# Attention in a two-layer token backbone: scores queued earlier, probabilities turned by a product with a scaled identity

## Chip, cores and metric

The kernel runs on one core of a Trainium2 chip. The metric is the device time of one execution in microseconds. Three runs of the kernel before gave 4651.62, 4655.35 and 4656.76 us; their median is 4655.35 us.

## What is computed

Two layers over 256 context and 512 latent tokens, all in float32. Each layer projects the normalised tokens, runs four groups of four heads side by side (latent attention "mla", sliding-window attention "swa", neighbourhood attention "na", and a retention scan), projects back, and then applies an expert network that gathers 128 rows of two tables for each token. The change touches only the three softmax attentions. In the reference each of them is

```python
s = einsum("bhqd,bhkd->bhqk", q, k) * scale        # + mask or bias
p = softmax_f32(s)                                 # exp(s - max) / sum
o = einsum("bhqk,bhkd->bhqd", p, v)
```

A query block has 128 rows. Its keys are 768 wide in mla, 512 or 640 in swa (256 of context and two or three blocks of the band), 512 in na, and 256 for the context's own queries, which only layer 1 has.

## The kernel before

One program is written out by hand for each engine, with semaphores between them. The work of a softmax attention is a list of items, one for each query block and head (`attention_items`, L143); the first layer has 24 items for each kind of attention, 8 of them narrow context items, and the second has 16, so there are 120. Two neighbouring items form a pair, and their values are multiplied together.

The function `attention(kind)` stands once in the program of each of three engines, each time as a loop over i:

- PE (L722 to L829): in loop i it queues the scores of item i (`scores`, L737, for mla; `both_scores`, L754, for the pair i, i+1 in swa and na, in even loops only), then the turn of item i-2 (`turn`, L774: one transpose of 128 x 128 for each 128 keys, L780), then in even loops the values of the pair i/2-2 (`values`, L801, L809). In layer 1 some even loops end with a part of the next modulation vectors (`late_parts`, L608, products at L616), which has nothing to do with the attention.
- DVE (L1725 to L1765): in round i, once item i's scores are there, the mask or bias (L1739, L1741, L1745), the row maximum (L1746), its negative (L1748, L1750); then the reciprocal of item i-1's sum (L1758); then the copy of item i-2's turned probabilities out of their PSUM banks (L1765).
- ACT (L1301 to L1342): in round i the exponential of item i with its row sum (L1328, for swa also the sink's at L1326); then the scaling of item i-1's probabilities by the reciprocal of their sum, in place (L1335); in odd rounds the scaled copy of a pair's output to yT (L1316).

What waits for what, by semaphore: DVE's round i waits for `a_s` (scores of i), ACT's exponential for `a_nm` (negative maximum), ACT's scaling for `a_r` (reciprocal), PE's turn for `a_no` (scaled) and `a_pt` (the turned banks copied out), DVE's copy for `a_t` (turned), PE's values for `a_pt`. A new item's scores overwrite a PSUM bank, so they wait for `a_exp`, the exponential that last read it.

`score_banks` (L286) tells which of four banks an item's scores take: two of them where the item is wider than 512 or the kind is mla, so two items fit; otherwise one, so four items fit. `banks_free_at` (L293) gives how many exponentials must be done before a pair may be written. In the kernel before it sets only the value waited for, not the place in the queue.

Of the kernel before, what the change touches and what calls it, by code (L numbers as in the profile page):

```python
# [12 lines left out]
ACT = mybir.ActivationFunctionType  # L13
AX = mybir.AxisListType.X

P = 128
# [18 lines left out]
CH = 512  # L35
# [246 lines left out]
def width(spans):  # L282
    return sum(w for _, w in spans)
# [12 lines left out]
    return max([j + 1 for j in range(i) if mine & set(range(*score_banks(kind, j, items[j][2])))], default=0)  # L296


def build(nc, a, out):
    ctx = ExitStack()  # L300
    with ctx:
# [5 lines left out]
        def S(name):  # L307

            if name not in sems:
                sems[name] = ctx.enter_context(nc.semaphore(name))  # L310
            return sems[name]
# [6 lines left out]
        ident = sb("ident", [P, P])  # L318
# [18 lines left out]
        def view(at, shape, dt=None):  # L337

            n = int(np.prod(shape))
            assert at + n <= X_WORDS, (at, shape)  # L340
            v = X[:, at:at + n]
            if dt is not None:
                v = v.bitcast(dt)
            if len(shape) == 2:
                v = v.rearrange("p (a b) -> p a b", b=shape[1])
            elif len(shape) == 3:
                v = v.rearrange("p (a b c) -> p a b c", b=shape[1], c=shape[2])
            elif len(shape) == 4:
                v = v.rearrange("p (a b c d) -> p a b c d", b=shape[1], c=shape[2], d=shape[3])
            return v  # L350

        K = 256
# [12 lines left out]
        pr = view(75 * K, [2, TOK]); pT = view(81 * K, [2, TOK])  # L365
        prow = view(87 * K, [3, CH]); qrow = view(78 * K, [TILES, 384]); ckjunk = view(93 * K, [P])
        pr3 = view(75 * K, [3, TOK]); pT4 = view(84 * K, [4, TOK])
        ckvT = view(63 * K, [TOK]); kr_cols = ckvT[0:32, :]; ckv = view(66 * K, [TILES, P])

        rq = view(0, [2, TOK]); rk = view(6 * K, [2, TOK]); rkr = view(12 * K, [TILES, GW])  # L370
# [166 lines left out]
        def _(pe):  # L537
# [38 lines left out]
            for L in range(LAYERS):  # L576
# [145 lines left out]
                def attention(kind):  # L722
# [14 lines left out]
                    def scores(i):  # L737
                        t, h, spans = items[i]
                        if i >= 2:
                            pe.wait_ge(S("a_exp"), ab + i - 1)  # L740
                        q, k = ops(t, h)
                        q = q[:, t * P:(t + 1) * P]
                        at = 0
                        for first, w in spans:
                            done = 0
                            while done < w:
                                c = min(w - done, 512 - at % 512)
                                m = pe.matmul(ps[:, 2 * (i % 2) + at // 512, at % 512:at % 512 + c], q,
                                              k[:, first + done:first + done + c], start=True, stop=True)
                                done += c  # L750
                                at += c
                        m.then_inc(S("a_s"), 1)

                    def both_scores(i):  # L754

                        free = banks_free_at(kind, items, i)
                        if free:
                            pe.wait_ge(S("a_exp"), ab + free)
                        t, spans = items[i][0], items[i][2]
                        at = 0  # L760
                        for first, w in spans:
                            done = 0
                            while done < w:
                                c = min(w - done, CH - at % CH)
                                for e in range(2):
                                    q, k = ops(t, items[i + e][1])
                                    m = pe.matmul(ps[:, score_banks(kind, i + e, spans)[0] + at // CH, at % CH:at % CH + c], q[:, t * P:(t + 1) * P],  # L767
                                                  k[:, first + done:first + done + c], start=True, stop=True)
                                    if (first, w) == spans[-1] and done + c == w:
                                        m.then_inc(S("a_s"), 1)  # L770
                                done += c
                                at += c

                    def turn(i):  # L774
                        w = width(items[i][2])
                        pe.wait_ge(S("a_no"), ab + i + 1)
                        if i >= 1:
                            pe.wait_ge(S("a_pt"), ab + i)
                        for b in range(w // P):
                            m = pe.transpose(ps[:, 4 + b // 4, (b % 4) * P:(b % 4 + 1) * P],  # L780
                                             pr3[:, i % 3, b * P:(b + 1) * P], ident[:, :])
                        m.then_inc(S("a_t"), 1)

                    def value_rows(i):
# [16 lines left out]
                    def values(p):  # L801
# [8 lines left out]
                                              start=(b == 0), stop=(b == last))  # L810
                        m.then_inc(S("a_o"), 1)

                    for i in range(N + 4):
                        if i < N and kind == "mla":
                            scores(i)
                        if i < N and kind != "mla" and i % 2 == 0:
                            both_scores(i)
                        if 2 <= i <= N + 1:
                            turn(i - 2)
                        p = i // 2 - 2  # L820
                        if i >= 4 and i % 2 == 0:
                            values(p)
                            if L < LAST and p in MOD_PAIRS[kind]:
                                late_parts(kind, MOD_PAIRS[kind].index(p))
                            if L < LAST and p - 1 == MOD_PAIRS[kind][-1]:
                                late_sum(kind)
# [306 lines left out]
        def _(act):  # L1133
# [13 lines left out]
            for L in range(LAYERS):  # L1147
# [153 lines left out]
                def attention(kind):  # L1301
                    ab = att_base(kind, L)
                    items = attention_items(kind, L)
                    N = len(items)

                    def y_out(p):
                        act.wait_ge(S("a_o"), ab // 2 + p + 1)
                        t = items[2 * p][0]
                        kb = {"mla": 0, "swa": 2, "na": 4}[kind] + p % 2
                        src = ps[:, 7, 0:P]  # L1310
                        dst = yT[:, kb, t * P:(t + 1) * P]
                        if kind == "na" and t >= CT:
                            s0 = 2 * (t - CT)
                            dst = yT[:, kb, NCTX:TOK].rearrange("p (r s c) -> p s r c", r=ROWS, c=8)[:, s0:s0 + 2]
                            src = src.rearrange("p (s r c) -> p s r c", s=2, c=8)
                        nc.scalar.activation(dst, src, ACT.Copy, scale=beta[:, kb:kb + 1]).then_inc(S("a_ye"), 1)  # L1316

                    for i in range(N + 4):
                        if i < N:
                            w = width(items[i][2])  # L1320
                            act.wait_ge(S("a_nm"), ab + i + 1)
                            if i >= 3:
                                act.wait_ge(S("a_t"), ab + i - 2)
                            c = i % 32
                            if kind == "swa":
                                nc.scalar.activation(att[:, 3, c:c + 1], smallw[:, items[i][1]:items[i][1] + 1], ACT.Exp, bias=att[:, 1, c:c + 1])  # L1326
                            b0, b1 = score_banks(kind, i, items[i][2])
                            nc.scalar.activation(pr3[:, i % 3, 0:w], ps[:, b0:b1, :].rearrange("p a b -> p (a b)")[:, 0:w],  # L1328
                                                 ACT.Exp, scale=MLA_SCALE if kind == "mla" else 1.0,
                                                 bias=att[:, 1, c:c + 1], accum_out=att[:, 2, c:c + 1]).then_inc(S("a_exp"), 1)  # L1330
                        if 1 <= i <= N:
                            j = i - 1
                            w = width(items[j][2])
                            act.wait_ge(S("a_r"), ab + j + 1)
                            nc.scalar.activation(pr3[:, j % 3, 0:w], pr3[:, j % 3, 0:w], ACT.Copy, scale=att[:, 5, j % 32:j % 32 + 1]).then_inc(S("a_no"), 1)  # L1335
                        p = (i - 5) // 2
                        if i >= 5 and i % 2:
                            y_out(p)
                        if L < LAST and i >= 5 and i % 2 and p == MOD_PAIRS[kind][-1]:
                            late_rows(kind)  # L1340
                        if L < LAST and i >= 7 and i % 2 and p - 1 == MOD_PAIRS[kind][-1]:
                            late_out(kind)  # L1342
# [850 lines left out]
```

## Time and profile before

| | |
|---|---|
| median of three runs | 4655.35 us |
| the profiled execution, its own time | 4645.81 us |
| its span in the profile | 4644.0 us |
| mean granted clock of TensorE | 0.837 |
| busy: PE matmul, DVE, ACT, POOL | 66%, 67%, 20%, 32% |

Between the span and the execution's own time lie 1.8 us. The profiled execution is 9.5 us below the median. In the rows, PE is TensorE's matmuls, PEld its loads of the stationary operand, DVE is VectorE, ACT is ScalarE, POOL is GpSimd. A timeline row gives the start, the length of the merged run of instructions and, in brackets, the engine's idle time before it with what ended that. PEclk is the share of the full 2.4 GHz that TensorE was granted. The attention stages lie at 208 to 299 us (mla), 299 to 375 (swa) and 464 to 528 (na) in layer 1, and at 2925 to 2986, 2986 to 3039 and 3072 to 3117 in layer 2.

### The profile page before, as it was taken

The numbers are of one execution on the slowest core, as the hardware profiler recorded it, in microseconds if no ns is written. First come the engines' busy times: TensorE is split into PE (matmuls) and PEld (weight loads), VectorE is DVE, ScalarE is ACT, GpSimd is POOL, SyncE is SP. The second block draws the span as 40 slices with busy tenths as digits, with TensorE's granted clock in tenths as the row PEclk, the third lists the DMA queues.
The fourth block names the chain that finished last, engine by engine and source line by source line (L and its number), as shares of the span: only waits on it lengthen the run. The fifth ranks groups of instructions, "written<-read, shape, count | busy, mean of one in ns | idle before, by whom it ended". The sixth has DMA issues, their size and how long they took to land.

```text
span 4644.0 us, 49133 instructions
## 1 busy us (share of the span) xinstructions
PE 3083.7 (66%) x16352; PEld 1193.1 (26%) x16352; DVE 3120.6 (67%) x8343; ACT 907.4 (20%) x2468; POOL 1497.9 (32%) x1378
## 2 busy tenths in 40 slices
PE   6889898756885555544575787778885555455555
PEld 2445454311331111111121222455431111111111
DVE  1251436777777778777878764544687877877886
ACT  1242311111111111112111111451121111111211
POOL 0000112344343434444433432010244444344443
PEclk8999999877997777787887998997996778778777
DMA  4252315999999999999999997122899999999998
GB/s 141 84 173 82 132 59 208 415 412 404 417 418 400 418 416 402 419 413 403 394 417 405 416 402 271 35 78 77 327 406 401 408 419 412 403 415 412 399 417 349
DMA packets 307838, 1518.48 MB, mean 327 GB/s; under 512 B 26144, under 2 KB 94240, under 8 KB 143744
## 3 DMA queue, kind: packets, MB, share of 16 engines
q0 software_dynamic: 185888, 1347.13, 70.6%
q1 hardware_dynamic: 87616, 133.07, 8.4%
q10 hardware_dynamic: 34080, 35.14, 2.2%
q8 instruction: 129, 2.11, 0.2%
q14 instruction: 125, 1.02, 0.1%
HBM read 1499.03 MB, written 16.20 MB: 326 GB/s over the span
## 4 chain that ended last, share of the span: by engine, by line
DVE 41%; PE 26%; DMA 20%; issue 7%; ACT 4%; POOL 1%; DVEq 1%; SPq 0%; ACTq 0%; POOLq 0%
DMA X<-in_uv_dram,X 18%; DVE X L2002 17%; PE ps L1096 6%; PE ps L565 6%; DVE X L2013 2%; ACT X L1547 2%; DVE X L1903 1%; DVE X L1901 1%; DVE X L1904 1%; DVE X L2009 1%; PE ps L1013 1%; PE ps L1079 1%; PE ps L809 1%; PE ps L890 1%; PE ps L780 1%
## 5 line engine op out<-in xcount | busy, mean ns | idle before, releaser
L1096 PE MATMUL ps<-X 64*64 64x512 f32 x2560 | 1608.6, 761 | 1290.0 <-DVE X L2013 1287.1
L2136 POOL DMA_INDIRECT X<-in_uv_dram,X x1280 | 1416.7, 1107 | 2173.9 <-PE ps L1099 1710.1
L2002 DVE CUSTOM_DVE_ANT_0 X<-yT,X 128x1024 f32<-128x1024 f32 x1280 | 1532.0, 1222 | 323.3 <-DMA X<-in_uv_dram,X 289.8
L1098 PE MATMUL ps<-X 64*64 64x512 f32 x2560 | 1608.8, 761 | 0.0
L1099 PE MATMUL ps<-X 64*64 64x512 f32 x2560 | 1608.7, 761 | 0.0
L1097 PE MATMUL ps<-X 64*64 64x512 f32 x2560 | 1608.7, 761 | 0.0
L1096 PEld LDWEIGHTS ps<-X 64*64 64x64 f32 x2560 | 353.6, 160 | 2447.6 <-DVE X L2013 1787.4
L1547 ACT ACTIVATE X<-X 128x1 f32<-128x1 f32 x1280 | 256.6, 202 | 2285.3 <-DVE X L2002 2253.2
L1099 PEld LDWEIGHTS ps<-X 64*64 64x64 f32 x2560 | 353.9, 160 | 0.0
L1098 PEld LDWEIGHTS ps<-X 64*64 64x64 f32 x2560 | 353.8, 160 | 0.0
L1097 PEld LDWEIGHTS ps<-X 64*64 64x64 f32 x2560 | 353.6, 160 | 0.0
L1013 PE MATMUL ps<-hT,wring 128*128 128x512 f32 (+3 forms) x768 | 297.9, 527 | 0.0
L2009 DVE TENSOR_TENSOR X<-X 128x2 f32<-128x2 f32 x640 | 102.8, 161 | 218.4 <-ACT X L1547 218.2
L2013 DVE TENSOR_TENSOR X<-wukv,X 128x128 f32<-128x128 f32 x640 | 187.5, 293 | 66.9 <-DVE X L2009 1.8
L1746 DVE TENSOR_REDUCE att<-ps 128x1 f32<-128x512 f32 (+3 forms) x120 | 86.9, 724 | 145.8 <-PE ps L767 94.5
L1013 PEld LDWEIGHTS ps<-hT,wring 128*128 128x128 f32 x768 | 137.8, 199 | 146.1 <-issue 133.5
L2105 POOL TENSOR_TENSOR X<-X 128x256 f32<-128x256 f32 x32 | 23.1, 724 | 458.3 <-DVE att L1750 448.6
L565 PE MATMUL ps<-wring,yT 128*128 128x512 f32 x320 | 144.8, 615 | 8.6 <-DVE X L1860 3.7
L565 PE MATMUL ps<-wring,hT 128*128 128x512 f32 x336 | 146.3, 594 | 2.0 <-ACT X L1264 0.8
L780 PE MATMUL ps<-ident,X 128*128 128x128 f32 x512 | 88.2, 301 | 69.7 <-ACT X L1335 67.6
L1765 DVE COPY X<-ps 128x512 f32<-128x512 f32 (+3 forms) x120 | 86.4, 720 | 53.9 <-PE ps L780 53.5
L1079 PE MATMUL ps<-wring,hT 128*128 128x512 f32 (+2 forms) x288 | 119.8, 551 | 2.6 <-DMA wring<-in_w_in_dram 2.6
(288 smaller groups left out, 3524.8 us busy)
## 6 DMA issues: line engine op xcount, KB each, us to landing
wring<-in_ada_w_dram SPq DMA_DIRECT2D x48, 1024.0 KB, 5.6
wring<-in_w_in_dram SPq DMA_DIRECT2D x36, 1024.0 KB, 10.2
wring<-in_peer_wq_dram SPq DMA_DIRECT2D x24, 1024.0 KB, 25.7
X<-in_uv_dram,X POOLq DMA_INDIRECT x1280, 13.7
wring<-in_w_out_dram SPq DMA_DIRECT2D x8, 1024.0 KB, 5.0
X<-scores ACTq DMA_DIRECT2D x64, 128.0 KB
X<-mods ACTq DMA_DIRECT2D x15, 512.0 KB, 9.1
ahead<-X ACTq DMA_DIRECT2D x18, 256.0 KB, 8.0
```

Of the source, the lines that this page charges most:

```text
L565: m = pe.matmul(ps[:, t, c0:CH], hT_or_y[0][:, k, t * P:(t + 1) * P], wring[:, g % WRING, kk, c0:CH], start=(k == 0), stop=(k == KD - 1))
L1013: m = pe.matmul(ps[:, 4 + j % 2, at:N], by_columns(wq[0])[:, k, j % 2 * P:(j % 2 + 1) * P], hT[:, k, c0 + at:c0 + N], start=(k == 0), stop ...
L1079: m = pe.matmul(ps[:, 4 + n_ % 4, c0:CH], hT[:, k, t * P:(t + 1) * P], wsl(wa[0], k, c0, CH), start=(k == 0), stop=(k == KD - 1))
L1096: pe.matmul(ps[0:HD, h, :], dg(slice(0, HD), s), v0[0:HD], **ends)
L1097: pe.matmul(ps[HD:P, 2 + h, :], dg(slice(HD, P), s), v0[HD:P], **ends)
L1098: pe.matmul(ps[HD:P, h, :], dg(slice(0, HD), s + 1), v1[0:HD], **ends)
L1099: m = pe.matmul(ps[0:HD, 2 + h, :], dg(slice(HD, P), s + 1), v1[HD:P], **ends)
L1547: nc.scalar.activation(agel[:, s:s + 1], adot[:, s:s + 1], ACT.Gelu).then_inc(S("gel"), 1)
L2002: v.tensor_tensor_reduce(uvr[:, slot, 0:D], h2[:, t, :], uvr[:, slot, 0:D], 1.0, 0.0, ALU.mult, ALU.add, adot[:, s_:s_ + 1]).then_inc(S("d ...
L2009: v.tensor_tensor(adot[:, both], agel[:, both], gstage[:, both], ALU.mult).then_inc(S("wt"), 1)
L2013: v.tensor_tensor(dgs[:, s_ % DGRING:s_ % DGRING + BATCH, :], ident2.unsqueeze(1).to_broadcast([P, BATCH, HD]), adot[:, both].unsqueeze(2) ...
L2136: g.indirect_dma_start(uvr[:, slot, :], None, a["uv"], bass.IndirectOffsetOnAxis(ap=istages[i % 2][:, s:s + 1], axis=0)).then_inc(S(f"uv{s ...
```

## The change

On PE, `turn` is no longer a transpose against the identity. It multiplies the unscaled probabilities, as the stationary operand, by a diagonal matrix that holds the reciprocals of the row sums; the product is both turned and scaled. ACT makes that matrix: in place of scaling 256 to 768 columns of probabilities it scales the 128 columns of the identity into one of three buffers `inv3`. The turn now waits for both `a_exp` and `a_no`.

The scores' place in PE's queue is taken from a table. For mla item i's scores stand in loop i-1, one earlier than before. For swa and na a pair whose items are at most 512 wide stands in the loop that `banks_free_at` gives (two loops earlier where its neighbours are as narrow), and a wider pair stays in loop i. The order of the pairs is kept.

```diff
+def scores_order(kind, items):
+
+    at = {}
+    for i in range(0, len(items), 1 if kind == "mla" else 2):
+        if kind == "mla":
+            loop = max(i - 1, 0)
+        elif width(items[i][2]) > CH:
+            loop = i
+        else:
+            loop = banks_free_at(kind, items, i)
+        at.setdefault(max([loop, *at]), []).append(i)
+    return at
...
+        inv3 = view(98 * K + P, [3, P])
...
                     def turn(i):
                         w = width(items[i][2])
+                        pe.wait_ge(S("a_exp"), ab + i + 1)
                         pe.wait_ge(S("a_no"), ab + i + 1)
                         if i >= 1:
                             pe.wait_ge(S("a_pt"), ab + i)
                         for b in range(w // P):
-                            m = pe.transpose(ps[:, 4 + b // 4, (b % 4) * P:(b % 4 + 1) * P],
-                                             pr3[:, i % 3, b * P:(b + 1) * P], ident[:, :])
+                            m = pe.matmul(ps[:, 4 + b // 4, (b % 4) * P:(b % 4 + 1) * P],
+                                          pr3[:, i % 3, b * P:(b + 1) * P], inv3[:, i % 3, :], start=True, stop=True)
                         m.then_inc(S("a_t"), 1)
...
+                    order = scores_order(kind, items)
                     for i in range(N + 4):
-                        if i < N and kind == "mla":
-                            scores(i)
-                        if i < N and kind != "mla" and i % 2 == 0:
-                            both_scores(i)
+                        for j in order.get(i, ()):
+                            if kind == "mla":
+                                scores(j)
+                            else:
+                                both_scores(j)
                         if 2 <= i <= N + 1:
                             turn(i - 2)
...
                             j = i - 1
-                            w = width(items[j][2])
                             act.wait_ge(S("a_r"), ab + j + 1)
-                            nc.scalar.activation(pr3[:, j % 3, 0:w], pr3[:, j % 3, 0:w], ACT.Copy, scale=att[:, 5, j % 32:j % 32 + 1]).then_inc(S("a_no"), 1)
+                            nc.scalar.activation(inv3[:, j % 3, :], ident[:, :], ACT.Copy, scale=att[:, 5, j % 32:j % 32 + 1]).then_inc(S("a_no"), 1)
```

## Rows read from the trace of the kernel before

**Rows 1.** The page, part 4: the chain that ended last, shares by line

```profile
DMA X<-in_uv_dram,X 18%; DVE X L2002 17%; PE ps L1096 6%; PE ps L565 6%; DVE X L2013 2%; ACT X L1547 2%; DVE X L1903 1%; DVE X L1901 1%; DVE X L1904 1%; DVE X L2009 1%; PE ps L1013 1%; PE ps L1079 1%; PE ps L809 1%; PE ps L890 1%; PE ps L780 1%
```

**Rows 2.** The windows of the six attention stages; columns: engines, PEclk, DMA share

```profile
208.00:299.00 91.00, 76.43 (x546) 43.39 (x546) 41.17 (x97) 39.79 (x85) 2.46 (x4) 0.94 0.55 191
299.00:375.00 76.00, 57.88 (x463) 33.48 (x462) 46.95 (x146) 40.87 (x111) 0.00 (x0) 0.89 0.51 171
464.00:528.00 64.00, 51.98 (x422) 28.14 (x421) 39.08 (x112) 34.48 (x88) 12.26 (x17) 0.92 0.55 189
2925.00:2986.00 61.00, 48.56 (x354) 33.16 (x352) 33.89 (x66) 30.73 (x56) 2.48 (x4) 0.97 0.07 22
2986.00:3039.00 53.00, 33.90 (x296) 25.46 (x296) 37.10 (x106) 28.92 (x73) 0.00 (x0) 0.90 0.16 50
3072.00:3117.00 45.00, 31.56 (x262) 21.81 (x263) 34.22 (x90) 25.04 (x58) 11.78 (x17) 0.92 0.28 104
```

**Rows 3.** Groups on ACT; columns: name, count, busy us, mean ns, idle before

```profile
L1335 ACT ACTIVATE X<-X,att 128x512 f32<-128x512 f32 (+3 forms) x120 | 88.6, 738 | 0.0
...
L1408 ACT ACTIVATE X<-X,rsm 128x128 f32<-128x128 f32 x16 | 4.9, 395 | 0.0
```

**Rows 4.** Groups on PE by form, the transposes of the probabilities

```profile
L780 PE MATMUL ps<-ident,X 128*128 128x128 f32 x512 | 88.2, 301 | 69.7 <-ACT X L1335 67.6 <-DVE X L1765 2.1
```

**Rows 5.** Timeline of PE, plain f32 products; columns: start, us, instruction, idle

```profile
592.08 5.52 PE L903 MATMUL ps<-X 128*128 128x128 f32 x48
```

**Rows 6.** Timeline of PE, one pair of MLA heads, layer 2

```profile
2964.55 0.87 PE L780 MATMUL ps<-ident,X 128*128 128x128 f32 x6 [1.14 <-ACT X L1335]
2965.36 1.53 PE L809 MATMUL ps<-X 128*64 128x128 f32 x24
2966.82 1.56 PE L748 MATMUL ps<-X 96*128 96x512 f32 x4
2968.21 0.82 PE L780 MATMUL ps<-ident,X 128*128 128x128 f32 x6
2968.87 1.46 PE L748 MATMUL ps<-X 96*128 96x512 f32 x4
2971.46 0.87 PE L780 MATMUL ps<-ident,X 128*128 128x128 f32 x6 [1.14 <-ACT X L1335]
```

**Rows 7.** Timeline of PE and DVE, one pair of neighbourhood heads, layer 2

```profile
3088.04 0.66 PE L780 MATMUL ps<-ident,X 128*128 128x128 f32 x4 [0.18 <-ACT X L1335]
...
3088.63 1.09 PE L809 MATMUL ps<-X 128*64 128x128 f32 x16
...
3090.71 0.66 PE L780 MATMUL ps<-ident,X 128*128 128x128 f32 x4 [0.99 <-ACT X L1335]
...
3091.30 1.13 PE L767 MATMUL ps<-X 64*128 64x256 f32 x8
...
3092.46 0.43 DVE L1745 TENSOR_TENSOR ps<-ps,X 128x256 f32<-128x256 f32 x1 [0.37 <-PE ps L767]
...
3092.62 0.66 PE L780 MATMUL ps<-ident,X 128*128 128x128 f32 x4 [0.19 <-ACT X L1335]
```

**Rows 8.** Timeline of PE, two neighbourhood pairs and a modulation part, layer 1

```profile
498.12 0.66 PE L780 MATMUL ps<-ident,X 128*128 128x128 f32 x4 [0.19 <-ACT X L1335]
...
499.73 1.92 PE L616 MATMUL ps<-wring,X 128*32 128x512 f32 x16
...
508.07 0.66 PE L780 MATMUL ps<-ident,X 128*128 128x128 f32 x4 [0.19 <-ACT X L1335]
```

**Rows 9.** Timeline of PE, scores of two wide sliding-window pairs, layer 1

```profile
339.55 1.35 PE L767 MATMUL ps<-X 64*128 64x256 f32 x12 [1.17 <-ACT X L1328]
...
346.48 1.35 PE L767 MATMUL ps<-X 64*128 64x256 f32 x12 [1.09 <-ACT X L1328]
```

**Rows 10.** Timeline of PE, the end of the MLA stage, layer 2

```profile
2978.37 0.88 PE L780 MATMUL ps<-ident,X 128*128 128x128 f32 x6 [2.43 <-ACT X L1335]
```

**Rows 11.** Windows of ten microseconds, layer 1's sliding-window stage

```profile
320.00:330.00 10.00, 7.54 (x54) 5.45 (x55) 6.79 (x21) 5.38 (x15) 0.00 (x0) 0.68 0.51 196
```

## Prediction

> **What bounds the kernel now.** I read the page's chain of waits first. It goes mostly through the expert network: gathers, L2002, L1096 and what follows them. The attention's own products hold 1% at L809 and 1% at L780 [rows 1]. So the change can only act through the length of six attention stages, which stand one after another with the rest of the kernel. The windows give them: 91 + 76 + 64 us in layer 1 and 61 + 53 + 45 us in layer 2, together 390 us or 8.4% of the span. In none of them is DMA above 0.55, and in each PE is the busiest or nearly the busiest engine: 84%, 76%, 81%, 80%, 64% and 70% [rows 2]. The reader is to see that ACT, which the change relieves, is nowhere the fullest engine, and that PE, which it loads, has little room.
>
> Next I read what PE waits for. Before its 512 transposes it sat idle 69.7 us, 67.6 of them for ACT's scaling [rows 4]. That is what the change is after. In an MLA pair of layer 2 the shape is plain: transposes, values, scores, transposes, scores, then 1.14 us of waiting before the next transposes, with a period of 2971.46 - 2964.55 = 6.91 us [rows 6]. In a neighbourhood pair the period is 3092.62 - 3088.04 = 4.58 us, with idle of 0.99 and 0.19 us before transposes; DVE waits only 0.37 us for scores [rows 7].
>
> **What ACT gains.** L1335 runs 120 times at a mean of 738 ns, 88.6 us in all. The new instruction scales 128 columns; L1408, an activation of 128 columns with a per-row scale in SBUF, takes 395 ns [rows 3]. So ACT is rid of 120 x (738 - 395) ns = 41 us, and each turn may begin some 0.34 us sooner after its exponential. Nothing of these 41 us is on the path except where PE stands waiting for them.
>
> **What PE pays.** The old turn is one instruction for a block of 128 keys (512 instructions in rows 4 for 512 blocks). Six of them take 2968.87 - 2968.21 = 0.66 us, 0.11 us each [rows 6]. The new one is an ordinary float32 product of the same shape. The nearest row is L903, 128 x 128 by 128 columns: 24 products of the code show as 48 instructions in 5.52 us [rows 5], 0.23 us each with the last one's latency, about 0.223 without it. So a block costs 0.113 us more, 0.68 us for a turn of 768 keys, 0.45 us for one of 512, and over 512 blocks 58 us of PE time at full clock. Bounds of this price: 0.10 us more (two passes that hide their loads perfectly) and 0.22 us more (the same, where the clock stands at its lower level). I take 0.113, since both rows are of dense streams at full clock. This is the term that decides: 58 us of new PE work against 69.7 us of idle before the turns, and not all of that idle can be filled.
>
> A rule of the Trainium skill speaks against the change more strongly than the rows do. The page "TensorE: Matmul & The Clock Gate", section "Terms", says that the transpose mode is "4× faster for FP32". By that rule a block would cost 0.44 us in place of 0.11, and the sum would be 512 x 0.33 = 169 us of new PE work; what it would make of the time is rival C. The trace has a factor of two for the same shape, by the 48 instructions and 5.52 us of rows 5, and the trace decides.
>
> **MLA, scores one loop earlier.** With the scores of item i+1 queued in loop i, an exponential and an inverse have a whole loop before PE asks for them, so the 1.14 us go. What is then late is PE itself. The pair summed by start-to-start distances of rows 6: values 1.46, scores 1.39, turn 0.66 + 0.68, scores 1.28 to 1.39 (1.39 with its exposed load, 1.46 as a bar), turn 0.81 + 0.68. That is 6.96 to 7.07 us in place of 6.91. A pair with a modulation part carries 1.92 us of L616 [rows 8] in both kernels. DVE needs 4 us of such a pair and ACT less, so neither ends last. Fourteen steady pairs in the two layers at +0.05 to +0.15 us: +1 us.
>
> **Neighbourhood attention, scores two loops earlier.** Same sum from rows 7: turn 0.59 + 0.45, values 1.09 (2.08 less the 0.99 of waiting), turn 0.59 + 0.45, scores 1.13 (1.32 less 0.19). That is 4.3 us, of which I take some 0.1 for latency that a stream without waits hides: 4.2 us as PE's floor. DVE's floor is the period less what it waits, at most 4.2 us. The third bound is the chain from a turn over DVE's copy, the next item's bias and maximum, its exponential and the inverse back to the turn two items on. Its links are in the same stretch, and it is about 4.2 us too. Three limits so near each other do not run at their lowest; I take 4.3, and 4.58 - 4.3 = 0.28 us for each of seven pairs in layer 2: -2 us. In layer 1 every second pair has a modulation part. Two pairs take 508.07 - 498.12 = 9.95 us now [rows 8], and PE's floor after is 2 x 4.2 + 1.9 = 10.3 us: +0.3 us for four such twos, +1 us.
>
> **Sliding window.** The wide pairs keep their place: their scores wait 1.17 and 1.09 us for the exponential that frees their banks, and the period is 6.93 us [rows 9]. That chain is scores, DVE's two rounds, exponential. The scaling is not on it, and the longer turn (+0.57 us for five blocks) fits in the idle time. Change: nothing. If that cover were gone it would cost 0.57 us for each of eight wide pairs, 5 us. The narrow band pairs at the end of the stage get their scores earlier, but DVE is nearly full there: -0.5 us.
>
> **Context items of layer 1.** Twelve pairs with 256 keys. Their waits are short and each pair pays 4 x 0.113 us; earlier scores win a little more than this: -1.5 us, between -3 and +1.
>
> **Starts and ends.** At an end PE now waits 2.43 us for the last scaling [rows 10]. With the last item's scores a loop earlier and an inverse in place of the scaling I expect 1.1 us there. At a start the first exponential is waited for as before. Over six stages: -2.5 us.
>
> **What new waits stand behind.** The turn's wait on the exponential is nothing, as the inverse comes after it on ACT. Scores that wait for a bank now hold up the turn behind them on PE, and with it DVE's copy and the next maximum behind that copy. In mla they wait for an exponential one loop old, in na likewise, so this bites only at a start. POOL's and SP's queues are not touched.
>
> **Sum.** +1 - 2 + 1 + 0 - 0.5 - 1.5 - 2.5 = -4.5, call it -4 us. Against the profiled execution, 4645.8 - 4 = 4642; it lies 9.5 us below the median of the runs, so for the median 4655.35 - 4 = 4651. A measurement of this kernel can tell about 0.2%, 9.3 us, from no change; this is inside. With the price of a block between its bounds, and the context items between theirs, the forecast's own range is 4643 to 4660.
>
> **Rival A, the clock recovers: faster.** In the attention stages the granted clock is 0.94, 0.89, 0.92, 0.97, 0.90 and 0.92 [rows 2]; the shortfall times the length is 5.5 + 8.4 + 5.1 + 1.8 + 5.3 + 3.6 = 30 us. It comes in stretches at the lower level, such as the 0.68 of one ten-microsecond window [rows 11]. If a PE that waits less keeps its upper level, half of this may return, -15 us, and with it the neighbourhood pairs reach their floors, another -1 us: 4655 - 4 - 16 = 4635. For it: PE waits for ACT in nearly every pair. Against it: the longest waits, at the starts of stages, stay. Chance 0.24.
>
> **Rival B, the turn is on the path of every item: slower.** DVE takes its work in a fixed order, so its next maximum stands behind the copy that waits for the turn. If the chain turn, copy, maximum, exponential, inverse, turn is what binds in all stages, earlier scores buy nothing, and each of 120 items pays the longer turn less the shorter ACT step: 512/120 x 0.113 = 0.48, less 0.34, 0.14 us at full clock, 17 us in all: 4672. It decides once a turn follows its inverse with no slack. For it: DVE's small waits for scores in rows 7. Against it: in MLA the turn has most of a loop of slack. Chance 0.17.
>
> **Rival C, a block costs four transposes: slower.** PE gets 169 us of new work and at most some 70 us of idle time to put it in [rows 4], so about 100 us are added: 4755. Rows 5 speak against it. Chance 0.03.
>
> **How the numbers follow.** The forecast has 0.56. The range must leave out no more than 2 in 10, so it reaches to A's and nearly to B's time: 4635 to 4668. Faster by over 0.2% (under 4646): A and 0.03 of the forecast, 0.27. Slower by over 0.2% (above 4664.7): B and C, 0.20. Within: 0.53.
>
> **What would show it.** Right: L780's products show as 1024 instructions, about 0.22 us for each block; ACT's L1335 group near 47 us; the MLA period of layer 2 near 7.0 us with no wait before the turns; the neighbourhood period near 4.3 us; the wide pairs still 6.9 us apart; stage lengths within 3 us of before each. Rival A would show as PEclk near 1 in the stages, B as waits of DVE's copy for the turn in every item, C as 0.44 us for a block. A stage outside the attention that changes its length would make the whole account wrong.

## The result, and the profile after

The changed kernel takes 4662.24 us at the median of 20 runs (4653.11 to 4669.34), the kernel before 4650.40 us at the median of its 20 (4642.76 to 4656.76). The ratio is 1.0025, 95% interval 1.0018 to 1.0031: 11.8 us slower. The profiled execution has a span of 4655.8 us, 11.8 us above the 4644.0 us of before, so the two traces can be compared directly.

The six attention stages of the changed kernel, each from its first scores to the start of the last instruction of its last values' product; columns as in [rows 2]:

```profile
202.50:290.40 87.90, 83.91 (x654) 56.71 (x656) 40.86 (x96) 30.94 (x84) 2.47 (x4) 0.98 0.56 196
293.70:368.40 74.70, 64.63 (x542) 44.15 (x544) 46.92 (x146) 32.69 (x108) 0.00 (x0) 0.91 0.45 150
462.90:526.50 63.60, 55.68 (x496) 37.43 (x496) 39.14 (x112) 27.35 (x84) 10.19 (x14) 1.00 0.51 177
2929.80:2989.80 60.00, 56.43 (x446) 43.90 (x448) 33.02 (x64) 22.53 (x55) 2.48 (x4) 1.00 0.07 23
2990.60:3043.90 53.30, 41.04 (x368) 34.49 (x368) 37.26 (x106) 22.85 (x71) 0.00 (x0) 0.94 0.15 50
3078.30:3126.10 47.80, 38.41 (x319) 30.91 (x320) 32.20 (x83) 19.00 (x55) 10.16 (x14) 0.89 0.24 89
```

Together they are 387.4 us. Measured in the same way, those of before are 89.8, 70.7, 60.6, 59.7, 52.4 and 41.8 us, 375.0 together. The attention has become 12.5 us longer and all the rest 0.7 us shorter. Inside the rest, parts move by up to 6 us and cancel: what lies ahead of the first attention stage is 5.7 us shorter, although nothing in it was changed. In the fourteen traces of this case it ends anywhere between 201.0 and 208.2 us, so this is scatter and not an effect of the change. PE is busy for 340 of the 387 us, and the granted clock is higher than in [rows 2] in five of the six stages.

Where the 12.5 us lie is seen by cutting each stage at the first values' product and at the last but one:

| us, after less before | start | middle | end | stage |
|---|---|---|---|---|
| mla, layer 1 | +0.7 | -2.0 | -0.6 | -1.9 |
| sliding window, layer 1 | +2.8 | +1.7 | -0.5 | +4.0 |
| neighbourhood, layer 1 | +0.2 | +3.5 | -0.7 | +3.0 |
| mla, layer 2 | +2.0 | -0.7 | -0.9 | +0.4 |
| sliding window, layer 2 | +1.2 | -0.8 | +0.5 | +0.9 |
| neighbourhood, layer 2 | +3.8 | +1.7 | +0.5 | +6.0 |
| sum | +10.7 | +3.4 | -1.6 | +12.5 |

The starts cost most, but a part of this comes from where the cut lies. With early scores the start holds the scores of one more item (mla) or one more pair in five of the six stages. PE spends 30.8 us on scores before the first values' products, in place of 24.6, and the rest of the stages lacks these 6.2 us. The turns in the same starts take 23.7 us in place of 14.5. So the longer turns are 9.2 us of new PE work in the starts alone.

The groups of the changed kernel that answer to [rows 3] and [rows 4] (line, engine, operation, count, busy us, mean ns, idle before):

```profile
L1782 DVE COPY X<-ps 128x512 f32<-128x512 f32 (+3 forms) x120 | 87.2, 727 | 125.4 <-PE ps L796 124.2
...
L796 PE MATMUL ps<-X 128*128 128x128 f32 x1024 | 149.4, 292 | 21.0 <-ACT X L1352 11.6 <-DVE X L1782 9.2
...
L1352 ACT ACTIVATE X<-ident,att 128x128 f32<-128x128 f32 x120 | 46.8, 390 | 2.8 <-DVE att L1775 2.8
```

The products show as 1024 instructions, as [rows 5] let expect. They keep PE busy for 149.4 us in place of 88.2. PE's idle time before the turn fell from 69.7 us to 21.0. But DVE's copy, which comes next, now waits 125.4 us for PE. In the kernel before its group was:

```profile
L1765 DVE COPY X<-ps 128x512 f32<-128x512 f32 (+3 forms) x120 | 86.4, 720 | 53.9 <-PE ps L780 53.5
```

So 49 us of waiting left PE, and 71 us of waiting arrived at DVE, which stands behind it.

An MLA pair of layer 2, PE alone, to be held against [rows 6]:

```profile
2957.74 1.53 PE L825 MATMUL ps<-X 128*64 128x128 f32 x24
2959.20 1.56 PE L763 MATMUL ps<-X 96*128 96x512 f32 x4
2960.59 1.50 PE L796 MATMUL ps<-X 128*128 128x128 f32 x12
2961.93 1.46 PE L763 MATMUL ps<-X 96*128 96x512 f32 x4
2963.24 1.58 PE L796 MATMUL ps<-X 128*128 128x128 f32 x12
2964.75 1.53 PE L825 MATMUL ps<-X 128*64 128x128 f32 x24
```

The period, from values to values, is 2964.75 - 2957.74 = 7.01 us, and there is no idle time in it: PE is the bound. A turn of six blocks takes 1.34 us where it took 0.66.

One neighbourhood pair of layer 2, PE, DVE and ACT, to be held against [rows 7]:

```profile
3098.59 0.69 DVE L1782 COPY X<-ps 128x512 f32<-128x512 f32 x1 [0.94 <-PE ps L796]
3099.20 0.42 DVE L1762 TENSOR_TENSOR ps<-ps,X 128x256 f32<-128x256 f32 x1
...
3099.65 0.69 DVE L1763 TENSOR_REDUCE att<-ps 128x1 f32<-128x512 f32 x1
...
3100.57 0.69 ACT L1346 ACTIVATE X<-ps,att 128x512 f32<-128x512 f32 x1 [1.89 <-DVE att L1767]
...
3101.24 0.39 ACT L1352 ACTIVATE X<-ident,att 128x128 f32<-128x128 f32 x1
...
3101.40 1.13 PE L782 MATMUL ps<-X 64*128 64x256 f32 x8 [0.73 <-ACT X L1346]
...
3102.46 1.16 PE L796 MATMUL ps<-X 128*128 128x128 f32 x8
...
3103.66 0.69 DVE L1782 COPY X<-ps 128x512 f32<-128x512 f32 x1 [0.94 <-PE ps L796]
```

This is a closed chain of 5.07 us: copy, bias (0.61), maximum (0.45), exponential (0.92), scores (0.83), turn (1.06), copy (1.20). The reader is to see that the scores' whole 1.06 us are in it. They wait for the exponential, and the turn that DVE's copy needs is queued behind them. Not all of the 1.06 us would go with them: the inverse that this turn needs is ready only at 3101.63 (L1352), and the turn starts at 3102.46, about 0.8 us later. Without the scores this chain would be some 4.3 us long, an estimate from these rows. Before, the period was 4.58 us.

The start of the same stage shows the same thing where it costs most:

```profile
3082.95 2.08 PE L782 MATMUL ps<-X 64*128 64x256 f32 x8 [2.65 <-ACT X L1346]
...
3084.96 2.07 PE L796 MATMUL ps<-X 128*128 128x128 f32 x8
3087.07 0.69 DVE L1782 COPY X<-ps 128x512 f32<-128x512 f32 x1 [3.60 <-PE ps L796]
...
3087.91 2.05 PE L796 MATMUL ps<-X 128*128 128x128 f32 x8 [0.87 <-DVE X L1782]
```

Scores of the third pair, let go by an exponential, go first, then the first turn; DVE's first copy idles 3.60 us. The granted clock from 3082.95 to 3087.03 us is 0.50, TensorE's lower level, and both take 2.1 us. In the kernel before, no scores that still had to wait stood in front of that turn:

```profile
3078.20 1.12 PE L780 MATMUL ps<-ident,X 128*128 128x128 f32 x4 [3.26 <-ACT X L1335]
...
3079.35 0.69 DVE L1765 COPY X<-ps 128x512 f32<-128x512 f32 x1 [1.25 <-PE ps L780]
```

There the copy waited 1.25 us, with the same granted clock of 0.50 during the turn. Of the 2.35 us between the two waits, 0.95 are the longer turn (2.07 in place of 1.12), and the other 1.4 are the scores in front of it.

### The profile page after: what moved, and what is told of

Its sections match the earlier page's. It is cut to its first block, busy times and chain, and to the rows that moved or that the text cites. A ratio compares the mean times of both kernels' runs of the same rounds, so it can differ in the third digit from the quotient of the medians.

```text
span 4655.8 us, 50163 instructions
## 1 busy us (share of the span) xinstructions
PE 3136.0 (67%) x16864; PEld 1259.4 (27%) x16864; DVE 3121.5 (67%) x8343; ACT 867.1 (19%) x2468; POOL 1494.7 (32%) x1378
## 4 chain that ended last, share of the span: by engine, by line
DVE 41%; PE 28%; DMA 18%; issue 7%; ACT 4%; POOL 1%; DVEq 1%; SPq 0%; ACTq 0%; POOLq 0%
DMA X<-in_uv_dram,X 16%; DVE X L2019 16%; PE ps L1114 7%; PE ps L580 6%; DVE X L2030 2%; PE ps L796 2%; ACT X L1564 2%; DVE X L1918 1%; DVE X L1920 1%; DVE X L1921 1%; DVE X L2026 1%; PE ps L1097 1%; PE ps L1031 1%; POOL X L2153 1%; PE ps L908 1%
## 5 line engine op out<-in xcount | busy, mean ns | idle before, releaser
L1782 DVE COPY X<-ps 128x512 f32<-128x512 f32 (+3 forms) x120 | 87.2, 727 | 125.4 <-PE ps L796 124.2
L796 PE MATMUL ps<-X 128*128 128x128 f32 x1024 | 149.4, 292 | 21.0 <-ACT X L1352 11.6
L796 PEld LDWEIGHTS ps<-X 128*128 128x128 f32 x1024 | 130.7, 199 | 56.2 <-issue 32.7
```

What stands on the lines that cost most here:

```text
L796: m = pe.matmul(ps[:, 4 + b // 4, (b % 4) * P:(b % 4 + 1) * P], pr3[:, i % 3, b * P:(b + 1) * P], inv3[:, i % 3, :], start=True, stop=True)
```

## Experiments

Each run below was timed beside the kernel before on the same chip; the runs fall into four groups, in which the kernel before came to between 4647.9 and 4650.2 us. So a difference in us between runs of different groups is good to 2 or 3 us, and the ratios are the fairer comparison. The stage sums are taken from each trace as above, one trace for each kernel. How far they can be trusted shows further below: four stages with the code of the kernel before came to 4.8 us more than in its own trace.

### The two parts of the change apart

The order alone (`turn` and ACT's scaling as before):

```diff
-                        pe.wait_ge(S("a_exp"), ab + i + 1)
...
-                            m = pe.matmul(ps[:, 4 + b // 4, (b % 4) * P:(b % 4 + 1) * P],
-                                          pr3[:, i % 3, b * P:(b + 1) * P], inv3[:, i % 3, :], start=True, stop=True)
+                            m = pe.transpose(ps[:, 4 + b // 4, (b % 4) * P:(b % 4 + 1) * P],
+                                             pr3[:, i % 3, b * P:(b + 1) * P], ident[:, :])
```

> Only the new places of the scores in PE's queue; the turn is again a transpose of probabilities that ACT has scaled. Theory (the product costs 0.11 us more for each of 512 blocks and this uses up what the order wins): the order alone is a gain, since an MLA pair then needs only about 5.7 us of PE in place of 6.9; 15 to 20 us faster than before, about 4633. Rival (the order is what costs, because scores now stand in front of the turn that DVE waits for): slower than before by 5 us or more, with the neighbourhood period above 4.58 us.

The product alone (scores where they stood before):

```diff
-                        for j in order.get(i, ()):
-                            if kind == "mla":
-                                scores(j)
-                            else:
-                                both_scores(j)
+                        if i < N and kind == "mla":
+                            scores(i)
+                        if i < N and kind != "mla" and i % 2 == 0:
+                            both_scores(i)
```

> Only the product with the scaled identity; the scores stand where they stood before. Theory: on the waiting chain of a pair the shorter ACT step (0.34 us less on average) nearly pays for the longer turn (0.48 us more), so 3 to 10 us slower than before, about 4656, and the neighbourhood period near 4.7 us. Rival (the product alone explains the result): 12 us slower, 4662. Rival (the order costs): no slower than before.

| | median us | ratio to before, 95% | stage sum us | MLA stages | the four others |
|---|---|---|---|---|---|
| before | 4647.94 beside the two parts, 4650.40 beside both | 1 | 375.0 | 149.5 | 225.5 |
| order alone | 4633.87 | 0.9968 (0.9956 to 0.9980) | 356.4 | 127.1 | 229.3 |
| product alone | 4657.40 | 1.0018 (1.0009 to 1.0027) | 384.5 | 150.5 | 234.0 |
| both | 4662.24 | 1.0025 (1.0018 to 1.0031) | 387.4 | 148.0 | 239.4 |

The order is a gain of 18.6 us in the stages, the product a loss. In the old order the product costs 9.5 us, in the new one 31.0 us (387.4 - 356.4), of which 20.9 fall in MLA. PE in an MLA pair of layer 2, with the order alone:

```profile
2944.89 1.53 PE L824 MATMUL ps<-X 128*64 128x128 f32 x24
2946.35 1.56 PE L763 MATMUL ps<-X 96*128 96x512 f32 x4
2947.74 0.82 PE L795 MATMUL ps<-ident,X 128*128 128x128 f32 x6
2948.40 1.46 PE L763 MATMUL ps<-X 96*128 96x512 f32 x4
2949.70 0.85 PE L795 MATMUL ps<-ident,X 128*128 128x128 f32 x6
2950.48 1.53 PE L824 MATMUL ps<-X 128*64 128x128 f32 x24
```

Values to values is 5.59 us, without idle time. So the early scores win 1.3 us a pair, and the product takes it back: 5.59 + 2 x 0.68 = 6.95, near the 7.01 measured. The product's price was hidden in the old order, in the 1.14 us of idle time of [rows 6], and stands open in the new one.

In the four other stages the order wins nothing even by itself (229.3 against 225.5 us, a difference inside the scatter of single traces). The product does cost there in the old order: 234.0 us, with a neighbourhood period in layer 2 of 4.77 us. With the order alone, layer 2's neighbourhood stage has a period of 4.57 us, the old one:

```profile
3082.83 0.69 ACT L1345 ACTIVATE X<-ps,att 128x512 f32<-128x512 f32 x1 [1.26 <-DVE att L1767]
...
3083.66 1.14 PE L782 MATMUL ps<-X 64*128 64x256 f32 x8 [1.24 <-ACT X L1345]
...
3084.73 0.66 PE L795 MATMUL ps<-ident,X 128*128 128x128 f32 x4
...
3085.42 0.69 DVE L1782 COPY X<-ps 128x512 f32<-128x512 f32 x1 [0.64 <-PE ps L795]
```

Again the exponential lets the scores go, and the turn follows them. The chain is the one above, 0.50 us shorter, which is the price of one turn of four blocks.

### The price of the product in its place

The changed kernel with single transposes of the unscaled probabilities. The division by the row sums is left out; everything else is kept.

> The changed kernel with transposes in place of the products, so the division by the row sums is left out; ACT still makes the scaled identities and all waits stay. It prices the product in its place. Theory: MLA is bound by PE, so it falls from about 7 to 5.7 us a pair; 20 to 28 us faster than the changed kernel, about 4638. Rival (the chain through DVE binds in all stages): 0.45 us for each turn on that chain only, less than 12 us faster.

Measured: 4629.22 us, ratio 0.9955 (0.9941 to 0.9968), 33 us less than the changed kernel; stage sum 353.1, MLA pairs of 5.6 us. The theory had named 20 to 28 us, so it was right in kind and 5 us short at its upper end. In the new order 512 blocks at 0.11 us more, 58 us of work, cost 33 to 34 us of time. Against the order alone the only difference is ACT's shorter step, 47 in place of 89 us of busy time. The stage sums differ by 3.3 us and the medians by 4.7, while the two intervals overlap. So the relief of ACT is worth a few us at most, and these runs don't tell it from nothing.

The same with each transpose made twice, so that a block takes PE's time of a product without being one (again without the division):

> The changed kernel with each product replaced by the same transpose made twice; the division by the row sums is left out, all waits and ACT's work stay. PE's time for a block is then the product's, about 0.22 us, without a product. Theory (the product costs by its PE time alone): stages and total as in the changed kernel, 387 us and 4661 us, and a granted clock as there. Rival (part of the result comes from what a product does to the clock): a granted clock in the stages as with single transposes, 0.86 to 0.94 where the changed kernel has 0.91 to 1.00, and 3 to 10 us slower than the changed kernel.

Its group on PE, to be held against L796 above, and the windows of layer 2's mla and sliding-window stages, then those of the order alone:

```profile
L797 PE MATMUL ps<-ident,X 128*128 128x128 f32 x1024 | 141.8, 284 | 22.8 <-ACT X L1353 13.4 <-DVE X L1783 8.9
```

```profile
2933.60:2992.90 59.30, 55.64 (x448) 42.30 (x448) 33.02 (x64) 22.54 (x55) 2.48 (x4) 1.00 0.07 23
2993.60:3046.10 52.50, 38.36 (x366) 31.27 (x368) 37.05 (x106) 22.80 (x71) 0.00 (x0) 0.97 0.16 51
```

```profile
2921.10:2971.10 50.00, 45.42 (x350) 31.89 (x352) 32.55 (x64) 30.95 (x55) 2.47 (x4) 1.00 0.07 27
2971.90:3025.00 53.10, 36.34 (x294) 27.57 (x296) 36.94 (x106) 28.66 (x71) 0.00 (x0) 0.84 0.16 50
```

Measured: 4656.93 us, ratio 1.0013 (1.0004 to 1.0022); the interval overlaps that of the changed kernel. The stage sum is 383.1 us and an MLA pair 6.9 us. So 30.0 of the 34.3 us that the product costs in the stages come back with PE's time alone; doubled transposes are also a little shorter than products, 141.8 against 149.4 us of busy time. The granted clock in the second of these stages is 0.97, with single transposes in the same order 0.84: transposes alone, doubled, show the higher clock too, so it needs no products. The rival falls.

### Where the early scores should stand

The changed kernel with the turn queued ahead of the scores in each loop:

```diff
+                        if 2 <= i <= N + 1:
+                            turn(i - 2)
                         for j in order.get(i, ()):
...
-                        if 2 <= i <= N + 1:
-                            turn(i - 2)
```

> The changed kernel with the turn queued ahead of the early scores in each loop. Theory: in the neighbourhood and narrow sliding-window stages DVE's copy no longer waits about 1 us for scores that stand before its turn; the neighbourhood period falls from 5.07 to about 4.3 us, MLA stays as it is; 6 to 10 us faster than the changed kernel, about 4654. Rival (PE is simply full): no change, 4662.

A clear miss: 4685.72 us, ratio 1.0088 (1.0074 to 1.0102), stage sum 413.9. MLA stayed at 148.1 us as expected. The wide sliding-window pairs went from 6.9 to 10.2 us in layer 2 and to 8.6 us in layer 1. Here is what their PE does in layer 2, and DVE's first operation on the new scores:

```profile
3036.22 1.35 PE L796 MATMUL ps<-X 128*128 128x128 f32 x10 [2.24 <-ACT X L1352]
...
3038.87 2.33 PE L796 MATMUL ps<-X 128*128 128x128 f32 x10 [1.30 <-ACT X L1352]
...
3041.13 1.98 PE L782 MATMUL ps<-X 64*128 64x256 f32 x12
...
3043.14 0.30 DVE L1756 TENSOR_TENSOR ps<-ps,swam 128x128 f32<-128x128 f32 x1 [4.71 <-PE ps L782]
```

The scores of these pairs wait for the newest exponential, which here starts at 3037.61 us. They are ready when it ends, but now stand behind a turn that waits for the inverse made after it. So they start 3.5 us after the start of that exponential, where the changed kernel has 0.9 us, and DVE idles 4.71 us for them. A part of this is the clock: between 3038.87 and 3043.11 us it is 0.60, and the turn takes 2.33 us where the one before it took 1.35. The neighbourhood period did not fall either, 5.2 us. So it is not enough to let the turn go first. Each queue position behind a waiting instruction has its own price.

Only MLA's scores early, the others in their old places, once with transposes and once with products:

```diff
-        elif width(items[i][2]) > CH:
+        elif kind != "mla":
             loop = i
```

> The kernel before with one thing changed: MLA's scores one loop earlier. Sliding-window and neighbourhood scores stand where they were, the turn is the old transpose. Theory (the order wins in MLA alone): MLA's two stages as in the run with the order alone, 127.1 us together, the four others as in the kernel before, 225.5 us; 352.6 in place of 375.0, so 22 us faster than before. Rival (stages take from each other, or the order wins in all kinds): no better than the order everywhere, 14 to 18 us faster.

> The changed kernel with only MLA's scores early; the others stand where they stood before the change. Theory: MLA 148.0 us as in the changed kernel, the four others 233.9 us as with the product alone, 381.9 in place of 387.4: 5 us faster than the changed kernel, and the neighbourhood period back from 5.07 to 4.8 us. Rival (the places in the other kinds do no harm): as the changed kernel.

With transposes: 4630.86 us, ratio 0.9960 (0.9946 to 0.9974), stage sum 357.5 where 352.6 was expected. MLA's stages were 127.2 us as foretold, but the others 230.3 us and not 225.5; layer 1's sliding window gave 2.4 us of this, layer 2's neighbourhood stage 1.7. These four stages have the code and the waits of the kernel before, so the 4.8 us are not an effect of the places inside them. What differs is the granted clock: 0.84 in place of 0.88 in layer 1's sliding window, 0.87 in place of 0.90 and of 0.92 in layer 2's sliding window and neighbourhood stages. Whether the shorter MLA stage ahead of them lowers it, as the rival would have it, or it is scatter, two traces don't show. Between this and the order everywhere there is no difference that these runs can tell. With products: 4655.26 us, ratio 1.0011 (1.0002 to 1.0020), stage sum 382.8 against 381.9 expected, neighbourhood pairs of 4.8 us. The ratio's interval overlaps that of the changed kernel. The stages are 4.6 us shorter, near the 5 us expected, but that is no more than the scatter just seen, and the traced execution was the slowest of the eleven (4662.81 us).

The narrow pairs' scores one loop later than their banks come free, with products and with transposes:

```diff
-            loop = banks_free_at(kind, items, i)
+            free = banks_free_at(kind, items, i)
+            loop = min(free + 1, i) if free else 0
```

> The changed kernel with the narrow pairs' scores one loop later than their banks come free, still one loop earlier than before. Then they do not wait for the newest exponential with the next turn queued behind them. Theory (in the changed kernel the scores' 1.06 us stand on the chain exponential, scores, turn, copy, maximum, exponential): the neighbourhood period of layer 2 falls from 5.07 to 4.2 to 4.5 us, 5 to 10 us faster than the changed kernel. Rival (products fill PE): no change.

> The same places with the old transposes and ACT's scaling. Theory: MLA as with the order alone, neighbourhood period near 4.1 us in place of 4.57, so 4 to 10 us faster than the order alone, about 23 us faster than before. Rival (DVE's own work is the limit of the narrow pairs): as the order alone, 15 us faster than before.

With products: 4659.52 us, ratio 1.0026 (1.0017 to 1.0035), no faster than the changed kernel. Layer 2's neighbourhood start fell from 15.1 to 10.4 us, which looks like the price of early scores in front of the first turn. But its granted clock was 1.00, where the changed kernel's was 0.66. The run with the same places and a second bank, further below, has 11.9 us at 0.71, so about 3 us are left for the places, and 2.1 of them are the scores of a fourth pair, which stand in this start in the changed kernel only. The period is 5.18 us, not 4.2 to 4.5. With transposes: 4633.55 us, ratio 0.9967 (0.9955 to 0.9979), as the order alone; the rival held for the time, with neighbourhood pairs of 4.52 and 4.18 us in turn. What holds the period with products now:

```profile
3098.34 1.09 PE L826 MATMUL ps<-X 128*64 128x128 f32 x16
...
3099.37 1.13 PE L783 MATMUL ps<-X 64*128 64x256 f32 x8
...
3100.43 1.16 PE L797 MATMUL ps<-X 128*128 128x128 f32 x8
...
3101.63 0.69 DVE L1783 COPY X<-ps 128x512 f32<-128x512 f32 x1 [1.16 <-PE ps L797]
...
3102.47 1.13 PE L797 MATMUL ps<-X 128*128 128x128 f32 x8 [0.88 <-DVE X L1783]
```

Values and scores, 2.1 us, stand ahead of one turn, and DVE's copy waits 1.16 us for it; the next turn then waits 0.88 us for this copy, since both use the same PSUM banks. To test the second half, narrow items' turned probabilities were put in two banks in turn:

```diff
-                        if i >= 1:
-                            pe.wait_ge(S("a_pt"), ab + i)
+                        alone = w <= CH and (i < 1 or width(items[i - 1][2]) <= CH) and (i < 2 or width(items[i - 2][2]) <= CH)
+                        if i >= (2 if alone else 1):
+                            pe.wait_ge(S("a_pt"), ab + (i - 1 if alone else i))
+                        tb = 4 + (i % 2 if w <= CH else 0)
```

> As the run with the narrow pairs' scores a loop later (products), and narrow items' turned probabilities take turns between two PSUM banks, so a turn waits for the copy before last. Theory (a narrow pair is held by turn and copy taking turns on one set of banks, 0.88 us of PE waiting in each pair, with values and scores in front of the other turn): the neighbourhood period of layer 2 falls from 5.18 to 4.3 to 4.6 us, and the kernel is 5 to 8 us faster than that run. Rival (DVE's fixed order of copy and next maximum is what holds it): period stays near 5.2 us.

> The same two banks and places with the old transposes and ACT's scaling. Theory: neighbourhood pairs near 4.1 us in place of 4.4, some 5 us faster than the same places without the second bank, about 25 us faster than before. Rival: no gain over MLA's early scores alone, 18 us faster than before.

> The fastest version so far (transposes, only MLA's scores early) with the two turned banks for narrow items. Theory: where scores stand at the pair's own loop the turn waits for ACT, not for the copy, so the second bank brings less than 2 us. Rival: 5 us, as in the other order.

With products the pairs of layer 2 take 5.1 and 4.3 us in turn, 4.7 on average in place of 5.18, the stage sum falls from 385.6 to 383.3 and the time is 4656.47 us, ratio 1.0015 (1.0006 to 1.0024). The bank was a part of the period, but the total's gain is within the intervals. With transposes and the same places: 4637.65 us, ratio 0.9975 (0.9966 to 0.9984), no gain; its pairs take 4.12 and 4.59 us in turn, 4.35 on average as without the second bank, and not 4.1. With only MLA's scores early and transposes: 4629.79 us, ratio 0.9958 (0.9944 to 0.9971), 1 us under the same without the second bank, as the theory said. The fastest kernels that leave nothing out are the order alone and MLA's scores early with one bank or two. Their intervals overlap each other's and that of the run with scores a loop later and transposes. By their ratios they lie 15 to 20 us under the kernel before and 27 to 31 us under the changed one.

## Why the prediction was wrong

The forecast was 4 us faster, and it became 12 us slower. That the measured 4662 lies inside the range of 4635 to 4668 is in part luck: the forecast started from a median of three runs, 4655.35, and the median of twenty was 4650.40. Two steps failed, the period of a neighbourhood pair and the starts of the stages. The price of a product and the MLA stage were right.

**The price of a block: right.** 0.22 us for a product and 0.11 for a transpose, 1024 instructions. L796's MLA turn is 1.34 us for six blocks. The Trainium skill's figure, four times for a float32 transpose ("TensorE: Matmul & The Clock Gate", section "Terms"), does not hold for these two instructions: the runs show a factor of two. Rival C is out.

**MLA: right.** 6.96 to 7.07 us were worked out, 7.01 measured; the two stages together changed by -1.5 us. The order alone shows that this nought is a gain of 22 us and a loss of 21.

**ACT: right.** 46.8 us of busy time after, and of the 42 us saved a few at most reach the time.

**Neighbourhood attention: wrong.** The step "I take 4.3" failed; 5.07 us was measured. It listed three limits (PE's sum, DVE's sum, and the chain from a turn over copy, maximum, exponential and inverse back to a turn) and left the scores' own 1.06 us out of the chain. They are on it, because the early place makes them wait for the newest exponential and the turn stands behind them. The chain that the text did list is some 4.3 us long by the rows of the changed kernel too, but no run with products came near it: 4.77 us with the product alone, 5.18 with the scores a loop later, 4.7 with a second bank. So taking the limits one by one was the mistake. In one queue, scores, values and turns push each other back, and moving the scores only changes which of them waits. The text had seen this queue ("Scores that wait for a bank now hold up the turn behind them") and then dismissed it with "in na likewise, so this bites only at a start". In layer 1 the two pairs with a modulation part went from 9.95 to 11.2 us, where 10.3 had been forecast. Over both layers the middles of the stages changed by +5.2 us in place of -1 (the whole stages by +9.0).

**Starts: wrong, and the largest term.** "At a start the first exponential is waited for as before" was costed at nothing, though the sentence quoted above says that the queue bites there. The starts cost 10.7 us; in layer 2's neighbourhood stage DVE's first copy waited 3.60 in place of 1.25 us. The queue is only one part. With the product alone, where the scores stand in their old places, the six starts are already 5.5 us longer than before, and with the order alone 3.7 us, some of it the scores of one more pair or item that the cut counts there. What the sum lacked at the starts is therefore above all the longer turn, which nothing hides when the first copy waits for it. Part of the size comes from the clock, which is at its lower level in parts of four of the six starts: a turn of four blocks is 2.07 us at a granted clock of 0.50, and 1.16 at full clock. The price per block should have been taken at both levels for the starts.

**Ends: right in sign.** -1.6 us against -2.5.

**Context items and sliding window.** The wide pairs kept 6.9 us as forecast. The layer 1 sliding-window stage became 4.0 us longer where -0.5 and a share of -1.5 had been put; 2.8 us of it are its start, of context items.

**Rival A** was half true. The granted clock rose, from 0.92 to 1.00 in layer 1's neighbourhood stage for one. Its shortfall times the length fell from 30 to 17 us. It did not become time won, because the PE work that was added is larger.

**Rival B** described the stages other than MLA: the turn is on DVE's path there, and the four of them cost 13.9 us. It was wrong for MLA. Its 4672 was 10 us too high, as the forecast was 11 too low.

**Outside the attention.** The text held that a stage there that changes its length would make the whole account wrong. The part ahead of the first stage did, by 5.7 us, but it does so from trace to trace whatever the kernel; this sign was too strict for single traces.

Still open is how much of the starts' cost is the queue and how much the clock. Layer 1's neighbourhood start is 6.8 us in the changed kernel, at a granted clock of 1.00, and 9.1 us with doubled transposes in the same queue, at 0.50. With one trace for each kernel this can't be averaged out.

## What to carry to other kernels

Split a change into its parts before summing: here one part wins 19 us of stage time and the other costs 31 behind it, and the sum of 12 shows neither. When an instruction moves ahead in an in-order queue, ask what it waits for and what waits behind it, and put its own length on the chain of the instruction behind. A cheaper step on an engine with slack, paid for on the engine that is nearly full, can be a loss even if idle time seems to cover it, since an improvement of the order takes that cover away, as it did in MLA here.

## What the runs showed that was not expected

With two transposes in place of one, the granted clock of layer 2's sliding-window stage was 0.97; it was 0.84 with the order alone and 0.94 in the changed kernel. Over all traces this stage has 0.76 to 0.90 with single transposes and 0.94 to 0.97 with products or doubled transposes, except 0.85 where the turn stood ahead of the scores.

Letting the turn go ahead of the scores cost 26 us of stage time over the changed kernel, 22 of them in the two sliding-window stages, where every wide pair waits for its scores.
